# A hybrid MLA and NSA decoder block on one core: one quarter of the output projection runs without an attention stage, and the root's table, a query part and the small value copies change places

## The chip, the cores and the metric

The kernel runs on one core of a Trainium2 chip. The metric is device time in microseconds of a whole execution. The kernel before took 1056.49 us, the median of three runs (1056.43 to 1059.41).

## The reference

One decoder layer over 256 tokens of width 2048, in float32. From one input projection come the inputs of two groups of heads: 8 MLA heads (latent queries and keys, causal softmax attention) and 16 NSA heads. Each NSA head adds three attentions with learned gates: over compressed blocks of keys ("cmp"), over selected blocks ("slc") and over a window ("win"). Here there are so few tokens that all blocks are selected and the window holds everything. Then

```
y = concatenate([rmsnorm(y_mla, mla_out_norm_w), rmsnorm(y_nsa, nsa_out_norm_w)])
h = h + y @ w_o
n = rmsnorm(h, mlp_norm_w)
h = h + square(relu(n @ w_up)) @ w_down
return rmsnorm(h, final_norm_w)
```

## The kernel before, in words

**Split weights.** Matmuls run in a reduced float32 format, so each operand is split into a high and a low part, and a product is three matmuls. The weights stream from HBM in "chunks" of up to 1 MB into four `raw` buffers. ScalarE writes the high part (`w_hi`, L580, for the later chunks L587), VectorE the low part (`w_lo`, L872), into two buffers each; TensorE uses a chunk when its low part is there, and frees its buffer when it is through. Chunks 21 to 32 are, in turns, the compression's weights (21, 23, 25, 27) and those of the NSA queries (22, 24, 26, 28 to 32). Chunks 33 to 48 are `w_o`: 33 to 40 multiply the MLA heads' output, 41 to 48 that of the NSA heads. After them comes the MLP.

**Stages.** Attention is a software pipeline. `STEPS` has 48 steps: steps 0 to 7 are the MLA heads, and then each pair of NSA heads has five, slc, win, slc, win, cmp. In stage i, `slot(i)` on TensorE makes the scores of step i (`score`, L1579 to L1583 for MLA, L1600 and L1601 for a slc and win pair, which takes its scores in the slc stage). It transposes the probabilities of step i - 4 (L1618, L1613) and multiplies them by the values for step i - 5 (L1645, L1646, L1632). ScalarE's `slot` copies transposed probabilities (L688, L686), writes the finished head pair's output (L698 to L702) and takes exponentials of the stage before (L707, L708), two pairs of them if that was a slc stage. VectorE's masks scores (L1021), turns sums into weights and applies them (L1048 to L1052), and writes the output's low part (L873). GpSimd adds up squares of the outputs (L508) and makes the bias tables.
In stages 12, 22, 32 and 42 the compressed scores of four heads come as one "piece": TensorE's L1567 into PSUM bank 5, VectorE's two additions L1011 and L1012 out of it. The slc stage after it waits for the second addition (`cs_in`) before its own second pair of matmuls writes to that bank. In stage 17 TensorE sums the squares of the MLA outputs (L1550), VectorE and GpSimd make the root of it; for the NSA outputs this happens at the entry `norm_n`, where ScalarE makes the root (L750 to L752).

**The order.** `PLAN` is a list written out by a program, and each engine walks through it and does its part of each entry: `("q", (c, n))` is quarter n of chunk c on TensorE (in the output projection six matmuls of 512 columns), `("hi", ...)` and `("lo", ...)` are ScalarE's and VectorE's parts of splitting a chunk or a half of one, `("s", i)` is stage i, `("a", (n, t))` adds a finished piece of the projection to the residual (VectorE, L1108), `("c", i)` makes query part i ready: VectorE scales it (L1115), ScalarE copies the high part of two halves (L758), VectorE subtracts (L872). Parts 0 and 1 share one buffer, and VectorE starts stage 0 when both are ready. `("k", "small_values")` copies the compressed values to three places (L1155 to L1157). Before, in the output projection each quarter of chunks 33 to 43 is followed by one stage, and the quarters of a chunk come in the order 0, 2, 1, 3. The last stage is 52, followed by chunk 44's quarters and the entry `norm_n`.
Nothing is scheduled at run time: the order is PLAN's, and the engines meet at semaphores. SP issues the loads of the chunks in their order, each when the low part of the chunk four before is made.

Of the kernel before, what the change touches and what calls it, by code (L numbers as in the profile page):

```python
# [11 lines left out]
ACT = mybir.ActivationFunctionType  # L12
# [37 lines left out]
C_IN, B_IN, UQ_PE, UQ_NOPE, UKV_K, UKV_V, WO_M, WO_N, MLP0 = 0, 8, 16, 17, 19, 20, 33, 41, 49  # L50
CMP = (21, 23, 25, 27)
A_IN = (22, 24, 26, 28, 29, 30, 31, 32)
# [14 lines left out]
STEPS = [("mla", h, h, 0) for h in range(MH)]  # L67
for _u in range(MH, 16):
    _a = 2 * (_u - MH)
    STEPS += [("slc", _u, _a, 0), ("win", _u, _a, 1), ("slc", _u, _a + 1, 0), ("win", _u, _a + 1, 1), ("cmp", _u, _a, 2)]  # L70
NMLA = MH
LAG = 4
# [10 lines left out]
PLAN = [("hi", (CMP[0] + 1, 0)), ("lo", (CMP[0] + 1, 0)), ("keys", 0), ("hi", (CMP[0] + 1, 1)), ("lo", (CMP[0] + 1, 1)), ("keys", 1),  # L83
        ("k", "rotary")]
for _c in range(CMP[0], A_IN[3] + 1):
    PLAN += [("w", _c)]
    for _half in range(2):
        PLAN += [(part, (_c + 1, _half)) for part in ("hi", "lo") if _c > CMP[0]]
        PLAN += [("rope", _c - A_IN[0])] if _c - A_IN[0] in (0, 1) and _half == _c - A_IN[0] else []
        PLAN += [("k", ("gelu1", "gelu2")[_half])] if _c == A_IN[3] else []  # L90
    PLAN += [("k", "values")] if _c == A_IN[0] else []
    PLAN += [("m", _c - CMP[1])] if 0 <= _c - CMP[1] < 4 else []
    PLAN += {CMP[1]: [("k", "rotary_k"), ("k", "rows")], CMP[2]: [("c", 0)], CMP[3]: [("k", "gelu0")], A_IN[3]: [("k", "turn")]}.get(_c, [])
_s = 0
for _c in A_IN[4:]:
    PLAN += [("q", (_c, 0)), ("q", (_c, 1)), ("hi", (_c + 1, None))]
    PLAN += [("lo", (_c + 1, None)), ("k", "project"), ("c", 1)] if _s == 0 else []
    PLAN += [("s", _s), ("q", (_c, 2)), ("q", (_c, 3))] + [("lo", (_c + 1, None))] * (_s > 0) + [("s", _s + 1)]
    _s += 2
assert _s == NMLA  # L100
PLAN += [("k", "out"), ("s", NMLA), ("k", "small_values")]
_s = NMLA + 1
ASIDE = {6: [("c", 2)], 11: [("c", 3)]}


def _step(s):

    if s > len(STEPS) + LAG:
        return [("k", "norm_n")] if s == len(STEPS) + LAG + 2 else []
    return [("s", s)] + ASIDE.get(s - NMLA, [])  # L110


ORDER = (((0, "hi", 0), (1, "lo", 0), (1, "hi", 1), (2, "lo", 1)), ((0, "hi", 0), (0, "lo", 0), (1, "hi", 1), (2, "lo", 1)))
for _c in range(WO_M, WO_N + 4):
    for _n, _part in enumerate((0, 2, 1, 3) if _c != WO_N + 3 else (0, 1, 2, 3)):
        PLAN += [("q", (_c, _part))]
        if _n == 2 and (_c - WO_M) % 4 == 3:
            PLAN += [("a", ((_c - WO_M) // 4, 0))]
        PLAN += [(part, (_c + 1, half)) for at, part, half in ORDER[_c == WO_N + 3] if at == _n]
        PLAN += _step(_s)  # L120
        if _n == 3 and (_c - WO_M) % 4 == 3:
            PLAN += [("a", ((_c - WO_M) // 4, 1))]
        _s += 1
assert _s > len(STEPS) + LAG + 2


# [9 lines left out]
def build(nc, a, out):  # L136
    with ExitStack() as ctx:
        def seq(base, *specs):

            made = []  # L140
            for name, shape, dt in specs:
                made.append(nc.alloc_sbuf_tensor_at(name, shape, dt, offset=base))
                base += (4 * int(np.prod(shape[1:])) + 31) // 32 * 32
            return (*made, base)
# [40 lines left out]
        ident, wcols, ones, r1, r1q, rc, rm, rn, ssq, root_w, A_AT = seq(  # L185
            F_AT, ("ident", [P, P], F32), ("wcols", [P, NPRM], F32), ("ones", [P, 1], F32), ("r1", [P, TT], F32),
            ("r1q", [P, TT], F32), ("rc", [P, 4], F32), ("rm", [P, TT], F32), ("rn", [P, TT], F32),
            ("ssq", [P, 16], F32), ("root_w", [P, 4], F32))
# [52 lines left out]
        def bank(b, n=512, p0=0, p1=P):  # L241
            return ps[p0:p1, b, 0:n]

        def pairs(ap):

            return ap.rearrange("p (k t) -> p k t", k=2)

        def sems(*names):
            return [ctx.enter_context(nc.semaphore(n)) for n in names]
# [42 lines left out]
        rest_ok, sqrt_ok, sqrt_table, root_n = sems("rest_ok", "sqrt_ok", "sqrt_table", "root_n")  # L292
# [258 lines left out]
        def queries(part):  # L551

            high = (q2a, q2b)[part // 2][:, :, 2 * (part % 2):2 * (part % 2) + 2, :]
            return high, qfa[:, :, :] if part < 2 else qfb[:, part % 2, :, :]
# [10 lines left out]
        def _(act):  # L565
# [7 lines left out]
            def split_hi(c, half=None):  # L573
                act.wait_ge(raw_in[raw_slot(c)], 16 * loads(c))
                if half == 0 and c - SPLIT in FREED:
                    act.wait_ge(w_half, c - SPLIT - FREED[0] + 1)
                elif c >= SPLIT:
                    act.wait_ge(w_used, c - SPLIT + 1)
                w0, w1 = columns(c, half)
                act.activation(w_hi[:, split_slot(c), w0:w1], raw[:, raw_slot(c), w0:w1], ACT.Copy)\  # L580
                    .then_inc(half_hi if half == 0 else hi_done, 1)
# [134 lines left out]
            for kind, i in PLAN:  # L716
                if kind == "hi":
                    split_hi(*i)
                elif kind == "s":
                    slot(i)  # L720
                elif kind == "keys":
                    act.wait_ge(kv_t, i + 3)
                    act.activation(k2h[:, 2 * i:2 * i + 2, :], pairs(bank(i)), ACT.Copy).then_inc(k_hi, 1)
                elif kind == "rope":
                    act.wait_ge(qp_t, i + 1)
                    for e in range(2):
                        r = slice(64 * e, 64 * e + 64)
                        m = act.activation(qs[r, 2 * i:2 * i + 2, e, :], pairs(bank(2 + i, 512, 64 * e, 64 * e + 64)), ACT.Copy)
                    m.then_inc(qs_hi, 1)
                elif kind == "m":  # L730
                    act.wait_ge(kn_out, 4)
                    act.wait_ge(kv_t, 4)
                    act.activation(kh[:, 2 * i:2 * i + 2, :], knT[:, 2 * i:2 * i + 2, :], ACT.Copy).then_inc(kh_ok, 1)
                elif i == "rotary_k":
                    act.wait_ge(qp_t, 3)
                    act.activation(kpT[:, :], bank(6, T), ACT.Copy).then_inc(qp_out, 1)
                elif i == "values":
                    act.wait_ge(w_used, UKV_V + 1)
                    act.activation(v_sb[:, 1, :], flat[:, 3072:4096], ACT.Copy).then_inc(v_rest, 1)
                elif i == "gelu0":  # L740
                    act.wait_ge(w_used, CMP[3] + 1)
                    act.activation(h1b[:, :, :], ps[32:32 + 2 * NC, 4:6, 0:CMP_HID], ACT.Copy).then_inc(g_low, 1)
                elif i == "gelu1":
                    act.wait_ge(g_sum, 1)
                    act.activation(h1a[:, :, :], h1c[:, :, :], ACT.Square).then_inc(g_sq, 1)
                elif i == "gelu2":
                    act.wait_ge(g_in, 1)
                    act.activation(h1b[:, :, :], h1b[:, :, :], ACT.Tanh, scale=float(np.sqrt(2 / np.pi))).then_inc(g_th, 1)
                elif i == "norm_n":
                    act.activation(rc[:, 3:4], ones[:, :], ACT.Sqrt).then_inc(sqrt_table, 1)  # L750
                    act.wait_ge(ysum_ok, 2)
                    act.activation(rn[:, :], ssq[:, 8:10], ACT.Sqrt).then_inc(root_n, 1)  # L752
                elif kind == "c":
                    act.wait_ge(q_in, i + 1)
                    high, full = queries(i)
                    for e in range(2):
                        r = slice(64 * e, 64 * e + 64)
                        act.activation(high[r, e, :, :], full[r, :, :], ACT.Copy).then_inc(q_hi, 1)  # L758
# [1119 lines left out]
```

## Time and profile before

| | |
|---|---|
| median of three runs | 1056.49 us |
| lowest and highest | 1056.43, 1059.41 us |
| the profiled execution | 1055.03 us |
| its span, first to last instruction | 1053.2 us |
| granted TensorE clock, mean | 0.998 |
| TensorE matmul busy | 1036.9 us (98%) |
| VectorE, ScalarE, GpSimd busy | 636.6, 503.6, 98.3 us |

All times on the trace's axis count from the first instruction. TensorE's matmuls overlap, and the ends of their spans are modelled, so a busy engine is not an engine at its peak. Idle time is what lies between such spans. "L872" is line 872 of the kernel before.

### The profile page before, as it was taken

To read this page: it belongs to the slowest core of one execution; us is meant where nothing else is said; L and a number is where in the kernel's file an instruction comes from. 1 tells how busy PE (TensorE), PEld (TensorE's weight loads), DVE (VectorE), ACT (ScalarE), POOL (GpSimd) and SP (SyncE) were. 2 spreads that over 40 slices of the span, in tenths; PEclk is the share of its full clock that TensorE was granted. 3 is DMA by queue.
4 is the path that set the end of the run, shared out by engine and by line. 5 is a ranking of instruction groups with operands and counts; after the bars stand their busy time and mean duration, and the time that the engine had idled before them with its cause. 6 is when DMAs were issued, how large, how long until landed. Compare 5 with 4: busy or idle time off the path is not lost.

```text
span 1053.2 us, 14374 instructions
## 1 busy us (share of the span) xinstructions
PE 1036.9 (98%) x5627; PEld 896.5 (85%) x5627; DVE 636.6 (60%) x761; ACT 503.6 (48%) x630; POOL 98.3 (9%) x153
## 2 busy tenths in 40 slices
PE   8999999999999999999999999999999999999996
PEld 7889999888878888888888888888888888888885
DVE  4655985988855555555555456545554655655666
ACT  4655855877754643344334334333433433433434
POOL 2135110643200100000000000000000000000002
PEclk9999999999999999999999999999999999999999
DMA  9576672342335556665565556656565556655662
GB/s 329 179 202 200 211 240 85 121 150 93 119 114 173 188 171 195 199 194 177 190 196 195 182 183 196 198 183 183 193 199 183 185 190 199 190 177 192 198 200 80
DMA packets 89137, 190.42 MB, mean 181 GB/s; under 512 B 8758, under 2 KB 29964, under 8 KB 88716
## 3 DMA queue, kind: packets, MB, share of 16 engines
q1 hardware_dynamic: 88668, 189.41, 56.4%
q10 hardware_dynamic: 432, 0.52, 0.2%
q8 instruction: 23, 0.38, 0.1%
q14 instruction: 14, 0.11, 0.0%
HBM read 187.82 MB, written 2.10 MB: 180 GB/s over the span
## 4 chain that ended last, share of the span: by engine, by line
PE 94%; DVE 3%; ACT 2%; issue 1%; DMA 0%; DVEq 0%; ACTq 0%
PE ps L1788 23%; PE ps L1372 15%; PE ps L1373 15%; PE ps L1376 15%; PE ps L1791 12%; PE ps L1645 1%; PE ps L1618 1%; PE ps L1661 1%; DVE w_lo L872 1%; PE ps L1662 1%; PE ps L1665 1%; PE ps L1445 1%; PE ps L1646 1%; ACT w_hi L580 1%; PE ps L1496 1%
## 5 line engine op out<-in xcount | busy, mean ns | idle before, releaser
L872 DVE TENSOR_TENSOR w_lo<-raw,w_hi 128x2048 fp32r<-128x2048 f32 (+4 forms) x198 | 401.4, 2030 | 352.3 <-ACT w_hi L587 289.3
L587 ACT ACTIVATE w_hi<-raw 128x2048 fp32r<-128x2048 f32 x119 | 228.1, 1917 | 399.3 <-PE ps L1376 200.7
L1788 PE MATMUL ps<-xT,w_hi 128*128 128x512 f32 x1024 | 279.4, 394 | 0.0
L1788 PEld LDWEIGHTS ps<-xT,w_hi 128*128 128x128 f32 x1024 | 176.1, 189 | 24.2
L1791 PEld LDWEIGHTS ps<-xT,w_lo 128*128 128x128 f32 x1024 | 157.1, 189 | 21.7
L1372 PE MATMUL ps<-w_hi,hidT 128*128 128x512 f32 x448 | 174.7, 390 | 0.0
L1373 PE MATMUL ps<-w_lo,hidT 128*128 128x512 f32 x448 | 174.5, 390 | 0.0
L1791 PE MATMUL ps<-xT,w_lo 128*128 128x256 f32 x1024 | 163.0, 281 | 0.0
L1376 PE MATMUL ps<-w_hi,hidT 128*128 128x512 f32 x448 | 138.2, 390 | 0.0
L580 ACT ACTIVATE w_hi<-raw 128x1024 fp32r<-128x1024 f32 (+3 forms) x75 | 103.9, 1391 | 67.1 <-PE ps L1376 41.6
L1376 PEld LDWEIGHTS ps<-w_hi,hidT 128*128 128x128 f32 x448 | 84.1, 188 | 17.6
L1373 PEld LDWEIGHTS ps<-w_lo,hidT 128*128 128x128 f32 x448 | 84.1, 188 | 17.2
L1372 PEld LDWEIGHTS ps<-w_hi,hidT 128*128 128x128 f32 x448 | 84.1, 188 | 17.1
L549 POOL TENSOR_TENSOR h_sb<-h_sb,fw 128x1024 f32<-128x1024 f32 x2 | 6.2, 3114 | 676.5 <-ACT sink L823 676.5
L1372 PE MATMUL ps<-w_hi,yT 128*128 128x512 f32 x128 | 54.0, 422 | 2.2 <-DVE w_lo L872 2.2
L1373 PE MATMUL ps<-w_lo,yT 128*128 128x512 f32 x128 | 50.2, 392 | 0.0
L1372 PE MATMUL ps<-w_hi,xT 128*128 128x512 f32 x112 | 39.7, 355 | 0.0
L1376 PE MATMUL ps<-w_hi,yT 128*128 128x512 f32 x128 | 39.7, 392 | 0.0
L1373 PE MATMUL ps<-w_lo,xT 128*128 128x512 f32 x112 | 37.9, 349 | 0.0
L1661 PE MATMUL ps<-xT,w_hi 128*128 128x256 f32 x128 | 36.8, 287 | 0.6 <-DVE w_lo L872 0.6
L1662 PE MATMUL ps<-xT,w_hi 128*128 128x256 f32 x128 | 36.2, 283 | 0.0
L1665 PE MATMUL ps<-xT,w_lo 128*128 128x256 f32 x128 | 36.2, 283 | 0.0
(337 smaller groups left out, 1272.9 us busy)
## 6 DMA issues: line engine op xcount, KB each, us to landing
raw<-in_w_up SPq DMA_DIRECT2D x64, 1024.0 KB, 5.2
raw<-in_w_down SPq DMA_DIRECT2D x64, 1024.0 KB, 5.4
raw<-in_w_o SPq DMA_DIRECT2D x16, 1024.0 KB, 5.5
raw<-in_w_in SPq DMA_DIRECT2D x8, 1024.0 KB, 5.3
raw<-in_w_in SPq DMA_DIRECT2D x8, 816.0 KB, 4.4
raw<-in_w_in SPq DMA_DIRECT2D x6, 832.0 KB, 9.0
raw<-in_mla_w_uq SPq DMA_DIRECT2D x12, 256.0 KB, 4.7
raw<-in_mla_w_ukv SPq DMA_DIRECT2D x4, 512.0 KB, 4.8
```

Of the source, the lines that this page charges most:

```text
L580: act.activation(w_hi[:, split_slot(c), w0:w1], raw[:, raw_slot(c), w0:w1], ACT.Copy)\
L587: act.activation(w_hi[:, j % SPLIT, :], raw[:, j % RAW, :], ACT.Copy).then_inc(hi_done, 1)
L872: return dve.tensor_tensor(dst, src, high.bitcast(F32), ALU.subtract)
L1372: pe.matmul(o, stationary(0, b, t), w_hi[:, slot, w], start=first, stop=False)
L1373: pe.matmul(o, stationary(0, b, t), w_lo[:, slot, w], start=False, stop=False)
L1376: m = pe.matmul(o, stationary(1, b, t), w_hi[:, slot, b * width + n0:b * width + n1], start=False, stop=last)
L1445: m = pe.matmul(flat[:, LOW[t] + n0:LOW[t] + n1], of_x(part, 2 * c + b, t), w_part[:, split_slot(c), CW * b + n0:CW * b + n1], start=c == ...
L1661: pe.matmul(o, w_hi[:, s, w], xT[:, 0, k, :], start=k == 0 and f == 0, stop=False)
L1662: m = pe.matmul(o, w_hi[:, s, w], xT[:, 1, k, :], start=False, stop=False)
L1665: m = pe.matmul(o, w_lo[:, s, w], xT[:, 0, k, :], start=False, stop=k == KT - 1 and f == 1)
L1788: pe.matmul(both, w_hi[:, slot, 512 * b + P * f:512 * b + P * f + P], xT[:, :, k0 + b, :], start=start and b == 0, stop=False)
L1791: m = pe.matmul(ps[:, b0 + f, 0:T], w_lo[:, slot, 512 * b + P * f:512 * b + P * f + P], xT[:, 0, k0 + b, :], start=False, stop=stop and b ...
```

## The change

Four things in `PLAN`, and one instruction taken out of another entry:

- Query part 0 (`("c", 0)`) moves from ahead of chunk 26's products to behind the low part of chunk 30, ahead of `project` and query part 1.
- `small_values` moves from behind stage 8 to ahead of stage 4.
- Chunk 33's quarter 1, third in the order, has no stage behind it any more, so that `(33, 3)` follows at once. All stages from 11 on come one quarter later against the projection: stage 52 now stands between quarters 0 and 1 of chunk 44. The side entries that hang on a stage (query parts 2 and 3) move with it; those that hang on a quarter (the residual additions, the splits) don't.
- The small activation that makes ScalarE load the root's table leaves `norm_n` and becomes an entry of its own, behind stage 49.

```
-    PLAN += {CMP[1]: [("k", "rotary_k"), ("k", "rows")], CMP[2]: [("c", 0)], CMP[3]: [("k", "gelu0")], A_IN[3]: [("k", "turn")]}.get(_c, [])
+    PLAN += {CMP[1]: [("k", "rotary_k"), ("k", "rows")], CMP[3]: [("k", "gelu0")], A_IN[3]: [("k", "turn")]}.get(_c, [])
...
-    PLAN += [("lo", (_c + 1, None)), ("k", "project"), ("c", 1)] if _s == 0 else []
+    PLAN += [("lo", (_c + 1, None)), ("c", 0), ("k", "project"), ("c", 1)] if _s == 0 else []
+    PLAN += [("k", "small_values")] if _s == 4 else []
...
-PLAN += [("k", "out"), ("s", NMLA), ("k", "small_values")]
+PLAN += [("k", "out"), ("s", NMLA)]
...
-        return [("k", "norm_n")] if s == len(STEPS) + LAG + 2 else []
-    return [("s", s)] + ASIDE.get(s - NMLA, [])
+        return [("k", "norm_n")] if s == len(STEPS) + LAG + 1 else []
+    return [("s", s)] + ASIDE.get(s - NMLA, []) + [("k", "root_table")] * (s == len(STEPS) + 1)
...
-        PLAN += _step(_s)
+        spare = (_c, _n) == (WO_M, 2)
+        PLAN += [] if spare else _step(_s)
...
-        _s += 1
+        _s += 0 if spare else 1
...
+                elif i == "root_table":
+                    act.activation(rc[:, 3:4], ones[:, :], ACT.Sqrt).then_inc(sqrt_table, 1)
                 elif i == "norm_n":
-                    act.activation(rc[:, 3:4], ones[:, :], ACT.Sqrt).then_inc(sqrt_table, 1)
                     act.wait_ge(ysum_ok, 2)
```

## Rows read from the trace of the kernel before

**Rows 1.** The chain that ended last, its shares by engine, from the page.
```profile
PE 94%; DVE 3%; ACT 2%; issue 1%; DMA 0%; DVEq 0%; ACTq 0%
```

**Rows 2.** Waits of TensorE, 120 to 330 us: us in total, times, longest.
```profile
PE ps L1372 <- DVE w_lo L872: 2.2, 1, 2.2
PE ps L1618 <- ACT probT L688: 1.6, 1, 1.6
PE ps L1661 <- DVE w_lo L872: 0.6, 1, 0.6
PE ps L1618 <- DVE prob L1052: 0.4, 1, 0.4
```

**Rows 3.** Windows: span; PE, PEld, DVE, ACT, POOL busy; clock, DMA share, GB/s.
```profile
188.00:203.00 15.00, 13.45 (x76) 11.21 (x76) 14.53 (x46) 14.84 (x46) 12.96 (x28) 1.00 0.14 55
...
240.00:296.00 56.00, 56.00 (x315) 47.81 (x315) 46.37 (x139) 40.41 (x116) 15.55 (x12) 1.00 0.33 106
```

**Rows 4.** Timeline, VectorE, query part 0: start, us, instruction [idle before <-releaser].
```profile
136.10 0.68 DVE L1115 TENSOR_TENSOR qfa<-ps,rrow 128x512 f32<-128x512 f32 x1
137.48 1.40 DVE L872 TENSOR_TENSOR q2a<-qfa,q2a 64x512 fp32r<-64x512 f32 x2 [0.70 <-ACT q2a L758]
```

**Rows 5.** Timeline, stages 0 and 2: VectorE's scores, TensorE's first matmul of stage 2.
```profile
157.75 0.29 DVE L1021 CUSTOM_DVE_ANT_0 prob<-ps,mask 128x128 f32<-128x128 f32 x1 [0.15 <-DVE q2a L872]
...
161.79 0.22 PE L1579 MATMUL ps<-kh,qh 128*128 128x128 f32 x1
...
163.13 0.29 DVE L1021 CUSTOM_DVE_ANT_0 prob<-ps,mask 128x128 f32<-128x128 f32 x1 [3.37 <-PE ps L1583]
```

**Rows 6.** Timeline, VectorE, the last of the small value copies.
```profile
191.79 0.42 DVE L872 TENSOR_TENSOR vcmp<-h1a,vcmp 30x256 fp32r<-30x256 f32 x1
```

**Rows 7.** Timeline, stage 10's copy on ScalarE and stage 11's transposes.
```profile
195.99 0.47 ACT L688 ACTIVATE probT<-ps 128x384 f32<-128x384 f32 x1
196.51 0.55 PE L1618 MATMUL ps<-ident,prob 128*128 128x128 f32 x3 [1.55 <-ACT probT L688]
```

**Rows 8.** Timeline, from stage 52 to chunk 45.
```profile
303.49 0.28 PE L1632 MATMUL ps<-probR,vcmp 96*128 96x256 f32 x1
...
305.12 0.74 POOL L508 TENSOR_TENSOR sqacc<-sqacc,sq 128x256 f32<-128x256 f32 x1 [9.95 <-ACT sq L702]
...
306.35 0.50 PE L1550 MATMUL ps<-ones,sqacc 128*128 128x1 f32 x4
...
306.95 1.28 ACT L750 ACT_TABLE_LOAD   x1
...
307.17 0.15 DVE L1086 TENSOR_SCALAR ssq<-ps 128x2 f32<-128x2 f32 x1
...
308.36 0.19 ACT L752 ACTIVATE rn<-ssq 128x2 f32<-128x2 f32 x1
...
309.44 1.28 DVE L1108 SCALAR_TENSOR_TENSOR h_sb<-ps,rn,h_sb 128x1024 f32<-128x1024 f32 x1
...
311.90 0.50 PE L1372 MATMUL ps<-w_hi,yT 128*128 128x512 f32 x1 [2.19 <-DVE w_lo L872]
```

**Rows 9.** Timeline, VectorE, query part 2's subtractions.
```profile
208.62 1.40 DVE L872 TENSOR_TENSOR q2b<-qfb,q2b 64x512 fp32r<-64x512 f32 x2 [0.94 <-ACT q2b L758]
```

**Rows 10.** Timeline, stages 22 and 23: VectorE's queue and TensorE's second pair of scores.
```profile
226.03 1.22 DVE L872 TENSOR_TENSOR w_lo<-raw,w_hi 128x1024 fp32r<-128x1024 f32 x1
...
227.51 0.28 DVE L1011 TENSOR_TENSOR pc<-ps,cbias 128x120 f32<-128x120 f32 x1 [0.26 <-PE ps L1567]
227.83 0.28 DVE L1012 TENSOR_TENSOR pc<-ps,pc 128x120 f32<-128x120 f32 x1
...
229.46 0.40 PE L1600 MATMUL ps<-k2h,q2a 128*128 128x512 f32 x1
...
230.88 1.27 DVE L1108 SCALAR_TENSOR_TENSOR h_sb<-ps,rm,h_sb 128x1024 f32<-128x1024 f32 x1
```

**Rows 11.** Timeline, ScalarE's copy in stage 51.
```profile
301.64 0.38 ACT L686 ACTIVATE probR<-ps 96x256 fp32r<-96x256 f32 x1 [1.78 <-PE ps L1613]
```

## The prediction, written before the kernel with the change was run

> **What bounds the kernel now.** The chain of waits comes first: its line by engine is nearly all TensorE [rows 1]. So an edit is worth only what it takes from TensorE's stops or adds to them. The second view is the list of waits, cut to TensorE between 120 and 330 us: four stops, of 2.2, 1.6, 0.6 and 0.4 us [rows 2]. The diff reorders nothing outside this stretch, and TensorE's instructions are the same ones in another order. The granted clock is 1.00 in the windows of rows 3, so no term comes from the clock. The third view, those windows, says why TensorE stops where the MLA heads pass into the NSA heads: between 188 and 203 us ScalarE is busy 14.84 of 15.00 us and VectorE 14.53 [rows 3]. The fourth view, the timeline, gives each stop its place and what is queued around it; it carries all that follows.
>
> **The parts.** "Stage i" is `slot(i)`, a "quarter" one q entry of PLAN.
>
> *Query part 0, from ahead of chunk 26 to behind the low part of chunk 30.* On VectorE the block runs from 136.10 (the scaling) over two ScalarE copies to the end of its subtractions, 137.48 + 1.40 = 138.88: 2.8 us [rows 4]. The low parts of chunks 27 and 28 stand behind it, and chunk 28's is what TensorE waits for 0.6 us [rows 2]. Without the block they are ready over 2 us sooner, so this stop goes. I count 0.8 gained: 0.6 idle, and 0.2 for the drain and refill of the array, which an idle figure leaves out. Bounds 0.5 and 1.0.
> In its new place the block stands ahead of part 1's block and of stage 0's scores on VectorE. Those now start at 157.75; 2.8 later less the 0.8 gained is 159.75, and they are through 0.6 to 0.7 later, at 160.4. The first instruction of TensorE that waits for them is stage 2's first matmul, now at 161.79, then at 161.0: 0.6 us to spare. VectorE idles 3.37 us ahead of stage 2's scores at 163.13 [rows 5], and that takes up the lateness before the low part of chunk 31. So I take 0; with the cover gone (VectorE 1 us later still) it costs 0.4 to 1.5. GpSimd waits for part 0's halves before it makes the first two bias tables; they come about 5 us later than now, and are first read in stage 8, some 30 us on. The block issues no DMA, and SP has nothing queued on it.
>
> *The small value copies, from behind stage 8 to ahead of stage 4.* Three VectorE instructions, the longest of 0.42 us [rows 6], together 1.0. In the new place VectorE waits for TensorE's scores, as it does before stage 2 [rows 5]: cost 0, and 0.3 at most if that idle time has been used up. In the old place they free 1.0 us of VectorE, of which I count nothing, because its next instructions wait for ScalarE's output copies, and ScalarE's queue is full [rows 3]. Bounds 0 and 0.3 gained.
>
> *Quarter (33,3) straight behind (33,1), without stage 11 between.* Now stage 11's transposes wait until 196.51 for the copy that ScalarE starts at 195.99, idle for 1.55 us [rows 7]. ScalarE's order up to that copy is the same, so the copy comes when it does now (here and below times are those of before, less what was gained earlier). TensorE has one quarter more to do until then. From 303.49 to 306.35 it does one small matmul and two quarters [rows 8], so a quarter is 1.4 us. The stop shrinks by 1.4; 0.15 to 0.3 of it stay. From there on every stage comes at its old time, and the quarters are one ahead. Bounds 1.0 and 1.7.
> Beside it ScalarE splits the first half of chunk 35 ahead of stage 12 and no longer behind it, so stage 12's copy is 1.0 us later. TensorE needs that copy behind one quarter (1.4) and stage 13's scores: 0, up to 0.5 lost.
>
> *Stage 17.* Its stop of 0.4 us [rows 2] is for the weights of stage 15. Ahead of these VectorE has query part 2's subtractions, for which it waits 0.94 us for ScalarE [rows 9], and then a low part. In the new order this low part (1.22, as in rows 10) comes ahead of stage 14, partly into those 0.94. I count 0.4 gained, bounds 0 and 0.5.
>
> *Stages 22 and 23: a new stop.* In the new order the first residual addition and the low part of chunk 37's second half stand ahead of stage 22 on VectorE and no longer behind it. VectorE starts chunk 37's first low part at 226.03, as now, because query part 3 ahead of it hangs on ScalarE's copies. Then come 1.22 for that, 1.27 for the addition and 1.22 for the second low part; with 0.08 of overlap between them stage 22's piece starts at 229.50. Its second addition, which now starts at 227.83, starts 0.32 after the piece and takes 0.28: 230.1. TensorE's stage 23 waits for that before its matmul of 229.46 overwrites the bank [rows 10]. New stop: 0.7, bounds 0 and 1.0. By the same count stage 27's weights have 0.1 us to spare. The second pair of additions, at stages 38 and 39, meets no piece; I add 0 for both, and 0.5 to the upper bound.
>
> *The root's table, and the end.* ScalarE idles 1.78 us ahead of its copy in stage 51, with no split since the copy before [rows 11]. In the new order there is no split between stages 49 and 50 either, and the table load stands there: 1.28 us [rows 8] and a dummy of about 0.2. It just fits: cost 0, bound 0.3.
> The Trainium skill's page "ScalarE: Activation LUTs", section "What ACT_TABLE_LOAD costs", says that every switch of sets costs 2.66 us, a drain of 1.38 on top of the load. The load here ends at 306.95 + 1.28 = 308.23 and the root starts at 308.36 [rows 8], so this trace shows no such drain. By the page the copy of stage 50 would be 1.1 us late, and the gain smaller by about that.
> At the end, stage 52 has one quarter between it and the sum over features where it has two now. From the value matmul (303.49) to the end of GpSimd's addition (305.12 + 0.74) it is 2.4 us, and 0.25 more until the sum's matmul can start. Two quarters cover that; one leaves a stop of 1.15. Then, all counted from that value matmul: sum 2.65; VectorE's mean, which now starts 0.8 behind the sum, 3.45 to 3.6; the root, with no table in its way, 3.9; from the root's end (308.55) to the addition (309.44) 0.9, so 4.8; from there to chunk 45 (311.90) 2.45, so 7.25. Now it is 311.90 - 303.49 = 8.4 [rows 8]. Chunk 45 starts 1.15 sooner behind stage 52, where the quarter moved ahead would be worth 1.4: 0.25 is handed back. Bounds 0.6 back and 0.2 gained. Had the table stayed, it would be about 0.9 more.
>
> **Sum.** -0.8 - 1.4 - 0.4 + 0.7 + 0.25 = -1.65 us. The profiled execution takes 1055.03 (span 1053.2 and 1.8 around it): 1053.4 with the change. The median of the runs is 1056.49, 1.46 above the profiled one, and against it the forecast is 1054.8.
>
> **Rivals.**
> *More is gained: 1053.8.* Stage 23's stop doesn't come and the rest at stage 11 goes: -1.65 - 0.7 - 0.3 = -2.65. For it: the small copies leave VectorE 1.0 us, and VectorE is busy only 46.4 of 56 us between 240 and 296 [rows 3]. Against it: query part 3's wait for ScalarE takes any lead away ahead of stage 22.
> *The stop only moves: 1056.2.* Two engines are full at the passage [rows 3], so TensorE, a quarter ahead, runs into the next copies at stages 12 and 13; all 1.4 are lost, -0.25. Against it: the last MLA output is copied in stage 12, and ScalarE's work per stage falls.
> *Slower: 1059.7.* Additions and low parts ahead of stage 22 put VectorE behind, and it stays behind: every pair of scores waits for the masking of the pair before. The price is 0.7 us at eight pairs (stages 23 to 40), 5.6 in place of 0.7, so -1.65 + 4.9 = +3.25. It decides once VectorE's spare time per stage is gone. For it: in the window from 188 us there is none. Against it: the 9.6 us that VectorE has free between 240 and 296.
> *The change doesn't do what it says.* The moved table makes stage 50 late by all of 1.5 us: -0.15, 1056.3, in size the second rival. Against it: rows 11.
>
> **How the numbers follow.** 0.3%, 3.2 us, is about what a measurement of this kernel can tell from no change. The forecast gets 0.58 (its own range -0.7 to -2.7), more gained 0.19, the stop that moves or the late table 0.15, slower 0.08. Over 3.2 gained needs the first rival and the bound of another term: 0.11. Over 3.2 lost is nearly all of the slower one: 0.07. Within: 0.82. The range leaves out the slower rival and the far end of the first: 1052.8 to 1056.9.
>
> **What would show it.** TensorE's waits after: none for a low part at chunk 28; stage 11's under 0.4 us; none at stage 17; a new one of 0.7 for VectorE's piece inside stage 23's scores; about 1 us at the sum over features, for GpSimd; about 1.3 for chunk 45's low part. The table load stands ahead of stage 50's copy and nobody waits behind it. It is wrong if the transposes of stages 12, 13 or 50 wait, if stage 2 waits for VectorE, or if stops at stages 25 and 27 follow that of 23.

## The result, and the profile after

| | before | after |
|---|---|---|
| median, six runs of each on one chip | 1056.81 us | 1052.31 us |
| lowest and highest | 1056.43, 1059.41 us | 1051.88, 1052.99 us |
| ratio, 95% interval | | 0.9948 [0.9936, 0.996] |
| the profiled execution, its span | 1055.03, 1053.2 us | 1052.3, 1050.5 us |

The medians are 4.5 us apart where 1.65 were forecast, and 1052.31 lies below the range. The profiled executions are 2.7 us apart. That difference between 4.5 and 2.7 is the first thing to explain: over all comparisons 58 timed executions of the kernel before lie between 1056.28 and 1059.92 us, and the profiled one, at 1055.03, is shorter than each of them.

The waits of TensorE between 120 and 330 us in the trace of after (us in total, times, longest) answer to [rows 2]:

```profile
PE ps L1375 <- DVE w_lo L875: 1.3, 1, 1.3
PE ps L1553 <- POOL sqacc L510: 0.8, 1, 0.8
PE ps L1603 <- DVE pc L1015: 0.5, 1, 0.5
PE ps L1621 <- ACT probT L690: 0.2, 1, 0.2
```

Lines of after are two or three higher than those of before. All six places came as forecast, nearly to size. The stop for chunk 28's low part and that of stage 17 are gone; of the one at stage 11's transposes 0.17 us is left; the one at chunk 45 fell from 2.19 to 1.29; two are new, at the sum over features and in stage 23. The timeline of TensorE (start, us, instruction, idle before it and who ended it) has them, and answers to [rows 7, 8, 10]:

```profile
194.63 0.55 PE L1621 MATMUL ps<-ident,prob 128*128 128x128 f32 x3 [0.17 <-ACT probT L690]
...
227.84 0.50 PE L1603 MATMUL ps<-k2h,q2a 128*128 128x512 f32 x1 [0.52 <-DVE pc L1015]
...
304.38 0.61 PE L1553 MATMUL ps<-ones,sqacc 128*128 128x1 f32 x4 [0.76 <-POOL sqacc L510]
...
309.17 0.50 PE L1375 MATMUL ps<-w_hi,yT 128*128 128x512 f32 x1 [1.29 <-DVE w_lo L875]
```

ScalarE's timeline has the table load between stages 49 and 50, with the copy of stage 50 behind it waiting for TensorE alone; the copy in stage 51, which answers to [rows 11]; and the root, 0.75 us idle ahead of it and no table load:

```profile
295.97 1.28 ACT L752 ACT_TABLE_LOAD   x1
297.27 0.20 ACT L752 ACTIVATE rc<-ones 128x1 f32<-128x1 f32 x1
297.86 0.49 ACT L690 ACTIVATE probT<-ps 128x384 f32<-128x384 f32 x1 [0.39 <-PE ps L1621]
...
300.12 0.38 ACT L688 ACTIVATE probR<-ps 96x256 fp32r<-96x256 f32 x1 [1.78 <-PE ps L1616]
...
305.22 0.20 ACT L755 ACTIVATE rn<-ssq 128x2 f32<-128x2 f32 x1 [0.75 <-DVE ssq L1089]
```

The order of TensorE's instructions is known, so the same instruction can be found in both traces, and the difference of two starts tells what a stretch gained. In this way the 2.7 us of the two traces split up:

| stretch | forecast | before to after |
|---|---|---|
| head, up to the transpose of the rotary keys (126.70 and 125.92), which the change doesn't touch | 0 | -0.8 |
| query part 0, from there to the transpose of the compression's `h1a` (149.31 and 147.44) | -0.8 | -1.1 |
| stage 11 (its transposes at 196.51 and 194.63, a quarter ahead) | -1.4 | -1.4 |
| stage 17 | -0.4 | -0.5 |
| stage 23 | +0.7 | +0.8 |
| the end (chunk 45 at 311.90 and 309.17) | +0.25 | +0.25 |

Without the head this is -1.95 for -1.65. The parts that the prediction priced are right to 0.3 us. What it lacks isn't among them.

### The profile page after: what moved, and what is told of

It is laid out like the page before. It is cut to its first block, busy times and chain, and to the rows that moved or that the text cites. A ratio compares the mean times of both kernels' runs of the same rounds, so it can differ in the third digit from the quotient of the medians.

```text
span 1050.5 us, 14374 instructions
## 1 busy us (share of the span) xinstructions
PE 1036.0 (99%) x5627; PEld 895.4 (85%) x5627; DVE 635.6 (61%) x761; ACT 503.2 (48%) x630; POOL 92.6 (9%) x153
## 4 chain that ended last, share of the span: by engine, by line
PE 96%; DVE 2%; ACT 1%; DMA 0%; issue 0%; DVEq 0%; POOL 0%; ACTq 0%
PE ps L1791 23%; PE ps L1375 15%; PE ps L1376 15%; PE ps L1379 15%; PE ps L1794 12%; PE ps L1664 1%; PE ps L1665 1%; PE ps L1668 1%; PE ps L1648 1%; PE ps L1621 1%; PE ps L1448 1%; PE ps L1649 1%; PE ps L1501 1%; PE ps L1500 1%; PE ps L1499 1%; DMA x_sb<-in_x 0%
```

## The experiments

Each run is named by what it changes. "Before" is measured anew beside each set of runs: 1057.24 us for the first four, 1057.22 for the next four, 1056.97 for the last three.

### The kernel before, unchanged

> The kernel before once more, unchanged, to see how far two measurements of the same program differ and what a second trace of it shows. Theory A (the profiled execution of before was an ordinary one, the rest of the measured gain is chance of a measurement): ratio 1.000 within 0.001, median about 1056.5, and the four stops of TensorE between 120 and 330 us again 2.2, 1.6, 0.6, 0.4 us, 4.8 in all. Theory B (the profiled execution of before was a short one, and most executions of it stop longer in the stretch that the change reorders): the median is again near 1056.8 and the trace has a span over 1054.5 with more than 5.5 us of such stops. Theory C (the head of the program, its first 12 us, varies by about 0.8 us from load to load): the stretch behind the head keeps its length to 0.1 us, and the span moves only with the head.

1057.08 us, ratio 0.9994 [0.9984, 1.0003], span of the profiled execution 1057.3. That is theory B; something of theory C holds too, and the section on the hardware has it. This trace has a stop that [rows 2] doesn't have (waits of TensorE, 120 to 330 us):

```profile
PE ps L1372 <- DVE w_lo L872: 2.2, 1, 2.2
PE ps L1618 <- ACT probT L688: 1.6, 1, 1.6
PE ps L1645 <- ACT ysb L698: 1.1, 1, 1.1
PE ps L1661 <- DVE w_lo L872: 0.6, 1, 0.6
PE ps L1618 <- DVE prob L1052: 0.4, 1, 0.4
```

Followed back through the timelines of TensorE, ScalarE and GpSimd it is a chain over three engines:

```profile
197.72 0.67 PE L1645 MATMUL ps<-probT,v_sb 128*128 128x256 f32 x2 [1.05 <-ACT ysb L698]
```
```profile
197.19 0.38 ACT L698 ACTIVATE ysb<-ps 128x256 f32<-128x256 f32 x1 [1.13 <-POOL sqacc L508]
```
```profile
188.09 6.41 POOL L529 TENSOR_SCALAR cbias<-cdist 128x30 f32<-128x30 f32 x16
...
196.19 2.02 POOL L508 TENSOR_TENSOR sqacc<-sqacc,sq 128x256 f32<-128x256 f32 x2
```

GpSimd's 16 compressed bias tables take 6.41 us. In the trace on which I predicted they took less, and the sum of squares came in time for ScalarE:

```profile
188.48 5.33 POOL L529 TENSOR_SCALAR cbias<-cdist 128x30 f32<-128x30 f32 x16
...
195.51 1.79 POOL L508 TENSOR_TENSOR sqacc<-sqacc,sq 128x256 f32<-128x256 f32 x2
```

So the profiled execution of before was a short one, without this stop. Four further traces with the copies in their old place have it (the next three runs and the one with the copies back), and no timed execution of before is as short as that one. From stage 11's transposes to those of stage 12 it took 3.29 us there; with the stop it is 4.53 (194.71 to 199.24, in the trace of the next run). The stop costs 1.24 us.
A second thing differs. The windows of this run (span; PE, PEld, DVE, ACT, POOL busy; granted clock, DMA share, GB/s) show the clock at its lower level, 1.2 GHz, for 6.8 us just behind the two stops of 1.55 and 1.05 us:

```profile
192.00:196.00 4.00, 2.56 (x14) 1.90 (x13) 3.84 (x16) 3.97 (x13) 3.95 (x10) 1.00 0.00 0
196.00:200.00 4.00, 2.83 (x12) 2.25 (x13) 3.48 (x4) 2.81 (x9) 3.86 (x5) 0.84 0.00 0
200.00:206.00 6.00, 6.00 (x23) 5.34 (x22) 3.84 (x11) 3.55 (x13) 1.52 (x3) 0.54 0.00 0
206.00:212.00 6.00, 6.00 (x35) 5.12 (x34) 3.77 (x16) 4.52 (x13) 3.85 (x3) 1.00 0.79 303
```

TensorE is busy throughout from 200 to 206 and does 23 matmuls where it does 35 in the 6 us behind. These are not the same matmuls, so the price of the drop is taken further down from one stretch in several traces.
The mean granted clock of each timed execution is on record as well, and it sorts the 63 of the kernel before (11 of this run, 52 measured beside the runs): 20 have 0.994 and take 1058.7 to 1059.9 us, 34 have 0.996 and take 1056.3 to 1057.7, nine have 0.997 or 0.998 and take 1056.2 to 1056.9. Every trace also has the lower level at the very end, behind TensorE's last matmul, where it costs nothing; those with no other drop have a mean of 0.997 to 0.999. A mean of 0.996 or less so tells of a drop in between; 0.997 can be either, as the trace of the table alone has it with a drop of 3.4 us.

### Query part 0 alone

```
-    PLAN += {CMP[1]: [...], CMP[2]: [("c", 0)], CMP[3]: ...
+    PLAN += {CMP[1]: [...], CMP[3]: ...
-    PLAN += [("lo", (_c + 1, None)), ("k", "project"), ("c", 1)] if _s == 0 else []
+    PLAN += [("lo", (_c + 1, None)), ("c", 0), ("k", "project"), ("c", 1)] if _s == 0 else []
```

> Only query part 0 is moved, to behind the low part of chunk 30. My sum had 0.8 us gained here, and the trace after shows about 1.1 from 126 to 149 us. Theory A: 0.8 to 1.1 us faster than before, ratio 0.9990 to 0.9992, the stop for a low part at chunk 28 gone and no new one in stages 0 to 8. Theory B (this part carries more than its term in most executions): 2 us or more faster, ratio under 0.998.

1054.89 us, ratio 0.9967 [0.9955, 0.998]. Chunk 28's stop is gone and nothing in stages 0 to 8 waits in its place, as forecast. The trace gives 1.1 us for it, the medians 2.35, which is theory B by the number. Its trace has the stops of 1.55 and 1.06 and no drop of the clock, and that is how the price of a drop can be read: see the section on the hardware. Five of its six executions have a mean clock of 0.998, where most of before have 0.996 or less: the drops have become rarer, though all stops but the first of 0.6 us are still there. Why, no run shows.

### The quarter without a stage alone

```
-        return [("k", "norm_n")] if s == len(STEPS) + LAG + 2 else []
+        return [("k", "norm_n")] if s == len(STEPS) + LAG + 1 else []
...
-        PLAN += _step(_s)
+        spare = (_c, _n) == (WO_M, 2)
+        PLAN += [] if spare else _step(_s)
...
-        _s += 1
+        _s += 0 if spare else 1
```

> Only the quarter without a stage; the root's table stays in norm_n and stands, as before, between the last split and the root. By my count: -1.4 at stage 11, -0.4 at stage 17, +0.7 at stage 23, and at the end 0.25 handed back plus 0.9 for the table that is in the way: 0.0 to -0.2 us, ratio 0.9998 to 1.0000. Rival (the table hides behind the wait for GpSimd's sum, since that sum is now late): the end costs 0.25 alone and the whole gives -0.9 us, ratio 0.9992. Theory B: this part carries 2 us or more, ratio under 0.998.

1055.02 us, ratio 0.9966 [0.9952, 0.9979]: 2.2 us gained where I had expected 0.0 to 0.2, or 0.9 by the rival. In its trace stage 11's stop is down to 0.2 and stage 17's is gone, stage 23's is 0.5, the one at the sum over features 0.8, all as in after. At chunk 45 it is 1.6 with the table in its old place, 1.3 without: there the table costs 0.3, and not the 0.9 that I had written: TensorE and VectorE now wait for GpSimd's sum, and most of the load fits beside that wait. The stop of 1.1 for GpSimd's sum is still there; but it stands alone now, with 0.2 ahead of it in place of 1.55, and the clock doesn't drop; none of the five executions has a mean clock under 0.997. The stops alone make 0.55 of the 2.2 (-1.4, -0.5, +0.8, and +0.25 and +0.3 at the end); the rest is likely the drop that is missing.

### The root's table alone

```
+    return [("s", s)] + ASIDE.get(s - NMLA, []) + [("k", "root_table")] * (s == len(STEPS) + 1)
...
+                elif i == "root_table":
+                    act.activation(rc[:, 3:4], ones[:, :], ACT.Sqrt).then_inc(sqrt_table, 1)
                 elif i == "norm_n":
-                    act.activation(rc[:, 3:4], ones[:, :], ACT.Sqrt).then_inc(sqrt_table, 1)
```

> Only the load of the root's table is moved to behind stage 49. Now the table ends at 308.25 and the sums are ready at 307.32, so the root comes 0.9 us sooner, and with it the addition, the low part of chunk 45 and TensorE: -0.9 us, ratio 0.9991, the stop of 2.2 us there 1.3. Rival (the load holds up ScalarE's copy of stage 50 or the splits behind it, by 1.1 us or more): no gain, 0 to +0.5 us, and a new stop of the transposes of stage 50 or 51. Theory B: 2 us or more, ratio under 0.998.

1055.96 us, ratio 0.9984 [0.9974, 0.9994]. Chunk 45's stop falls from 2.2 to 1.3 and nothing waits in stages 50 and 51. In this order the move is worth 0.9: two quarters cover GpSimd's sum here, so the table is what comes last. Its trace also has both stops at stage 11, and the clock at 1.2 GHz for 3.4 us behind them.

### The small value copies alone

```
+    PLAN += [("k", "small_values")] if _s == 4 else []
...
-PLAN += [("k", "out"), ("s", NMLA), ("k", "small_values")]
+PLAN += [("k", "out"), ("s", NMLA)]
```

> Only the small value copies are moved, to ahead of stage 4. The traces taken since show a stop that the profiled execution of before did not have: GpSimd makes its 16 compressed bias tables beside them in 6.4 us (in that one execution and in the one after the change in 5.3), its sums of squares come 1.1 us later, ScalarE's output copy waits for them and TensorE for that, 1.05 us at stage 11; and where this stop follows that of 1.55 us, the granted clock shows a dip to half of 3.4 or 6.8 us behind it. Theory A (the copies on VectorE are what slows GpSimd's tables; moving them pays through GpSimd, not through VectorE's queue): 16 tables in 5.3 us, no stop for ScalarE's output copy, no dip, and the median 1.2 to 3 us under before, 1054 to 1055.5. Theory B (the copies cost nothing, as I predicted, and GpSimd's time is chance): 6.4 us of tables again, the stop of 1.05 us is there, ratio 0.9997 to 1.0003.

1055.96 us, ratio 0.9981 [0.9972, 0.999], in 11 executions from 1053.94 to 1056.9. The tables take 5.31 us, and the waits of TensorE are those of [rows 2] again, without the 1.1. So this move, for which I had counted nothing, takes the stop away. The median gains 1.3. The executions fall into two groups: six with a mean clock of 0.996 take 1055.96 us and more, five with 0.997 or 0.998 take 1054.88 and less. The profiled execution, one of the longer ones, has the clock at its lower level for 3.4 us elsewhere, behind the stop of 2.18 us at chunk 45:

```profile
308.00:312.00 4.00, 1.82 (x9) 1.17 (x7) 3.25 (x7) 2.41 (x4) 0.00 (x0) 0.96 0.00 0
312.00:316.00 4.00, 4.00 (x12) 3.17 (x13) 3.21 (x2) 0.00 (x0) 0.00 (x0) 0.61 0.74 229
316.00:320.00 4.00, 4.00 (x19) 3.31 (x18) 0.00 (x0) 0.78 (x1) 0.00 (x0) 1.00 0.94 295
```

### The kernel after with the copies back in their old place

```
-    PLAN += [("k", "small_values")] if _s == 4 else []
...
-PLAN += [("k", "out"), ("s", NMLA)]
+PLAN += [("k", "out"), ("s", NMLA), ("k", "small_values")]
```

> The changed kernel with the small value copies back in their old place behind stage 8; the other three edits stay. Theory A (see the kernel with that edit alone): GpSimd's 16 tables take 6.4 us, the stop for ScalarE's output copy is back with 1.05 us, and since the 1.55 us stop ahead of it is only 0.2 here, no dip of the clock: 1.1 to 1.3 us slower than the changed kernel, about 1053.5, ratio to before near 0.9968. Theory B: as the changed kernel, 1052.3, ratio 0.9955.

1053.75 us, ratio 0.9965 [0.9952, 0.9979]: 1.4 above after, and its shortest execution (1053.09) is above the longest of after (1052.99). The tables take 6.41 us and the stop is back, 1.06 us, with no drop of the clock. With the run before, this shows that the copies' place decides on the stop, in either setting. It doesn't show how.

### After with chunk 45's low part ahead of the root

```
-... ((0, "hi", 0), (0, "lo", 0), (1, "hi", 1), (2, "lo", 1)))
+... ((0, "hi", 0), (0, "lo", 0), (1, "hi", 1), (1, "lo", 1)))
```

> The changed kernel with the low part of chunk 45's second half ahead of norm_n on VectorE and no longer behind the residual addition. It is computed while VectorE waits for the sum over features. If TensorE's 1.3 us stop ahead of chunk 45 is the chain root, addition, low part, then 1.22 us of the chain go and the mean comes up to 0.35 us later: 0.8 us faster than the changed kernel, 1051.5, the stop 0.4 to 0.5. Rival (the stop is set by the addition alone, which frees the PSUM banks, so that the low part was hidden): no difference, 1052.3.

1051.65 us (1051.3 to 1052.21), ratio 0.9946 [0.9933, 0.996], the lowest median of all. Its executions overlap with those of after, so the 0.65 between the two medians is not clear of the spread; the stop of 1.29 us that fell to 0.48 is. VectorE idled ahead of the mean of the squares; now it makes the second low part there, and chunk 45 waits 0.5 us for the residual addition where it waited 1.3 for the low part (VectorE's and TensorE's timelines):

```profile
304.70 1.23 DVE L875 TENSOR_TENSOR w_lo<-raw,w_hi 128x1024 fp32r<-128x1024 f32 x1 [0.77 <-ACT w_hi L582]
305.85 0.15 DVE L1089 TENSOR_SCALAR ssq<-ps 128x2 f32<-128x2 f32 x1
```
```profile
308.56 0.47 PE L1375 MATMUL ps<-w_hi,yT 128*128 128x512 f32 x1 [0.48 <-DVE h_sb L1111]
```

### The same, and chunk 37's second low part behind stage 22

```
-... for at, part, half in ORDER[_c == WO_N + 3] if at == _n]
+... for at, part, half in ORDER[1 if _c == WO_N + 3 else 2 if _c == WO_M + 3 else 0] if at == _n]
```

with a third row in `ORDER`, `((0, "hi", 0), (1, "lo", 0), (1, "hi", 1), (3, "lo", 1))`.

> As the kernel before in this list, and the low part of chunk 37's second half comes behind stage 22 on VectorE (behind quarter 3 of chunk 36). Stage 22's piece then starts 1.2 us sooner and TensorE's stop of 0.5 us (0.7 from start to start) in stage 23's scores goes: 0.5 to 0.8 us faster than the kernel before in this list, about 1050.9. Rival (VectorE's queue is full there, so the low part or the next weights are late in their turn): the stop moves to chunk 37's third quarter or to stage 27, and the time is the same, 1051.5, or more.

1051.72 us, ratio 0.9947 [0.9933, 0.996]: no gain over the run before. Stage 23's stop of 0.5 is gone, and one of 0.6 stands at the transposes that follow, for weights that VectorE applies:

```profile
239.47 0.52 PE L1622 MATMUL ps<-ident,prob 128*128 128x128 f32 x3 [0.55 <-DVE prob L1056]
```

VectorE has as much to do as before, and TensorE waits for it at a later place. That is the rival in kind; it had named chunk 37's third quarter or stage 27 for the place. That the one stop is the other one moved is read from their order and not tested further.

### What makes the tables late

The 16 tables are not slower one and all. The trace gives the shortest, the median and the longest of the 16 (ns), here for the first trace of before and then for the second:

```profile
L529 POOL TENSOR_SCALAR cbias<-cdist x16: 290/298/531, 188.5 to 193.4; 128x30 f32<-128x30 f32 x16
```
```profile
L529 POOL TENSOR_SCALAR cbias<-cdist x16: 290/320/1181, 188.1 to 193.3; 128x30 f32<-128x30 f32 x16
```

A single table, the last, takes 1.18 us. It starts at 193.3. VectorE's timeline has a subtraction with both inputs in SBUF that starts ahead of it and ends with it:

```profile
193.11 1.23 DVE L872 TENSOR_TENSOR w_lo<-raw,w_hi 128x1024 fp32r<-128x1024 f32 x1
```

In the first trace the last table started at 193.4 and the subtraction at 193.58: the table was ahead, and took 0.39 us.
The fork between the two traces lies one instruction earlier. Ahead of the subtraction VectorE writes the output's low part (L873), again with two tiles of SBUF to read, and the 15th table meets it, 0.07 us behind its start in the first trace and 0.09 in the second. In the first trace the write is the longer one, 0.55 us, and the table takes its 0.29; in the second the write takes 0.48 and the table 0.55, and so the last table comes 0.2 us behind the start of the subtraction (VectorE's timeline and the table alone, first trace, then second):

```profile
193.10 0.55 DVE L873 SCALAR_TENSOR_TENSOR yT<-ysb,wcols,yT 128x256 fp32r<-128x256 f32 x1
L529 POOL TENSOR_SCALAR cbias<-cdist x1: 291/291/291, 193.2 to 193.2; 128x30 f32<-128x30 f32 x1
```
```profile
192.71 0.48 DVE L873 SCALAR_TENSOR_TENSOR yT<-ysb,wcols,yT 128x256 fp32r<-128x256 f32 x1
L529 POOL TENSOR_SCALAR cbias<-cdist x1: 548/548/548, 192.8 to 192.8; 128x30 f32<-128x30 f32 x1
```

Theory C of the next three runs says that VectorE's long subtraction holds the last table off until it ends, and that the copies only bring the two together. Theory D says that the copies slow the tables as such.

**Before, with GpSimd's three memsets ahead of the last table.**

```
                     for h in range(NH):
+                        if h == NH - 1:
+                            for e in range(2):
+                                pool.memset(vpad[:, :, :, 2 * DK * e:2 * DK * e + DK], 0.0)
+                            pool.memset(pcs[...], 0.0).then_inc(v_zero, 1)
                         m = pool.tensor_scalar(cbias[:, h // 2, :, h % 2, :], ...)
                     m.then_inc(cb_ok, 1)
-                    for e in range(2):
-                        pool.memset(...)
...
```

> The kernel before, with one thing moved on GpSimd: its three memsets (about 1.17 us in all) stand ahead of the last of the 16 compressed bias tables instead of behind it; the small value copies stay in their old place. In the traces with the copies there, 15 tables take 0.29 to 0.55 us and the last takes 1.18, from 193.3 to 194.5 in the run of before, beside VectorE's low part of 1.23 us from 193.11. Theory C (VectorE's long subtraction holds GpSimd's last table off until it ends; the copies only make the tables 0.2 to 0.3 us too late to slip in ahead of it; memsets are not held off): the last table takes about 0.3 again, GpSimd's block ends about 0.85 us sooner, the stop at the value matmul of stage 11 shrinks from 1.1 to 0 to 0.3, gain 0.8 to 1.2 us plus rarer clock drops: 1055.0 to 1056.4 where before is at 1057.2. Theory D (the copies slow the tables as such): the block stays 1.1 us late, the 1.1 stop stays, no change.

1056.06 us (1054.04 to 1057.55), ratio 0.9985 [0.9975, 0.9995]. The copies are in their old place, and the stop of 1.1 is gone all the same. The memsets run beside VectorE's subtraction (193.99 to 195.22) at their usual length, and the last table is short. The 2.2 us stop at chunk 45 is still there, and six of the 12 executions have a mean clock of 0.996 and take 1056.8 us and more, the others 1055.3 and less:

```profile
188.97 5.26 POOL L533 TENSOR_SCALAR cbias<-cdist 128x30 f32<-128x30 f32 x15
194.17 0.99 POOL L531 MEMSET vpad<- 128x512 f32 x2
195.10 0.18 POOL L532 MEMSET pcs<- 128x96 f32 x1
195.24 0.29 POOL L533 TENSOR_SCALAR cbias<-cdist 128x30 f32<-128x30 f32 x1
```

**After, with one table made twice, 17 instructions for 16.** The first table is also made again at the end.

```
-                    for h in range(NH):
+                    pool.tensor_scalar(cbias[:, 0, :, 0, :], cdist[:, :, :], SLOPE[0], None, ALU.mult).then_inc(once, 1)
+                    for h in (*range(1, NH), 0):
+                        if h == 0:
+                            pool.wait_ge(once, 1)
...
```

> The kernel after, in which GpSimd makes the first compressed bias table twice, so 17 instructions of about 0.3 us in place of 16; the value copies are not there. Its 16th table started at 191.5 and ended 191.8, VectorE's low part runs from 191.69 to 192.91. Theory C (held off by the subtraction): the 17th table starts at 191.8 to 191.85 and takes about 1.15 us; GpSimd's sum is 1.1 us late, of which 0.13 is spare, and TensorE stops about 1.0 us at stage 11's value matmul: 1.0 to 1.3 us slower than after, 1053.3 to 1053.7. Theory D (only the copies contend): the extra table costs GpSimd 0.3 us, TensorE 0.0 to 0.3: 1052.3 to 1052.7.

1053.49 us, ratio 0.9961 [0.9948, 0.9975]: 1.2 us above after, for an instruction of 0.3. The last table took 1186 ns beside VectorE's subtraction of 1.22 us from 193.02, GpSimd's sum was late, and TensorE stopped:

```profile
L534 POOL TENSOR_SCALAR cbias<-cdist x1: 1186/1186/1186, 193.2 to 193.2; 128x30 f32<-128x30 f32 x1
```
```profile
197.62 0.67 PE L1651 MATMUL ps<-probT,v_sb 128*128 128x256 f32 x2 [1.11 <-ACT ysb L703]
```

There are no copies in this stretch, so theory D can't explain it. Nor is it the wait that the edit puts ahead of the last table: the table before it ends at 193.25, and the last one starts at 193.21.

**After with the copies back, and the memsets ahead of the last table.** The two edits shown above for these, on the kernel after.

> The kernel after with the value copies back in their old place (1053.75 us when measured) and the three memsets ahead of the last table. Theory C: the tables no longer meet VectorE's low part except for the last, which comes as that ends; GpSimd's sum comes 0.7 to 0.8 us sooner, the stop of 1.06 shrinks to 0.2 to 0.4: about 1053.0 (1052.7 to 1053.2). Theory D: 1053.75, stop unchanged.

1053.33 us (1052.24 to 1054.15), ratio 0.9963 [0.9949, 0.9976]. Its trace (span 1050.4) has neither the long table nor the stop, and the same four waits as after. That is theory C, by the trace. The times can't tell: the five executions spread over 1.9 us and overlap with those of the run with the copies back alone (1053.09 to 1054.33), and their median is 1.0 above after, just beyond the 1053.2 that I had given as the upper end. The one trace doesn't say what the longer ones hold; their mean clock is 0.997 to 0.999.

## Why the prediction was wrong

**The steps that held.** Place by place the forecast and the traces agree (the table above): chunk 28's stop went with nothing behind it, stage 11's shrank by the quarter of 1.4, stage 17's went, stage 23 got its new one, chunk 45 handed 0.25 back, and the table's new place cost nothing. Query part 0 gave 1.1 for 0.8, just beyond its bound of 1.0. By the Trainium skill's page "ScalarE: Activation LUTs", section "What ACT_TABLE_LOAD costs", stage 50's copy would have been late by the drain of 1.38; in the trace of after the activation starts at 297.27, 0.02 behind the load's end, and that copy waits 0.39 for TensorE.

**The step that failed** is this one: "In the old place they free 1.0 us of VectorE, of which I count nothing", with bounds 0 and 0.3. I looked for who waits for VectorE's results. What mattered is who is held up by VectorE while it works. Alone, the move gained 1.3 us; taken back, it cost 1.4. In the old place the copies leave it to a few hundredths of a microsecond whether GpSimd's last table comes ahead of VectorE's low part or behind its start, and five of the six traces with the copies there and the old order of the memsets have the table 0.2 us behind, 6.40 or 6.41 us for the block. Then the low part holds it off for its whole length, the sum of squares is 1.1 us late, ScalarE's output copy waits 1.13 and TensorE 1.05: 1.24 from stage to stage. Without the copies the block took 5.31 in each of the four traces. The margin is thin even so, 0.2 us in after (the last table at 191.5, the low part at 191.69), and one more table uses it up. What moves the table relative to the low part is small: from the first table to the last it is 4.9 us in after and 5.2 in the second trace of before, where the tables beside the copies and beside the write of L873 take longer.
The Trainium skill's page "SBUF — State Buffer", section "Who interferes with whom", has the rule: a VectorE instruction with two SBUF inputs contends with a GpSimd instruction that reads SBUF, not with one that only writes, the ports that the two share are an exclusive lock, and the order of issue decides who blocks. The traces agree: 1.18 for 0.3 beside 1.23, the memsets unchanged at 0.99, and a table ahead of the subtraction at 0.39. That VectorE is held off in its turn shows in 0.07 us at most, 0.55 for 0.48 at L873.

**What I took the sum against.** I wrote that the profiled execution is 1.46 below the median, and carried the difference over as if it were a constant around the kernel. In it was a stop that this one execution lacked, and the change takes that stop away. Counted in, -1.95 and -1.24 make -3.2 of the 4.5.

**The rest, 1.3 us,** is about the price of a drop of the clock, and there, most likely, a second step failed: "so no term comes from the clock", because it was 1.00 in [rows 3]. The drops are found behind long stops only: at stage 11 in two of the three traces that have both 1.55 and 1.05 there, at chunk 45 in two of the five with 2.2 there, and in none of the seven traces whose longest stop in these stretches is 1.6 or shorter, with no pair at stage 11. The mean clock of the timed executions says the same of more of them:

| kernels | executions with a mean clock of 0.996 or less |
|---|---|
| before (both stops at stage 11, 2.2 at chunk 45) | 54 of 63 |
| query part 0 alone (the same stops) | 1 of 6 |
| the table alone (both stops at stage 11) | 3 of 9 |
| the copies alone; the memsets first (2.2 at chunk 45) | 12 of 23 |
| the seven with neither, after among them | 0 of 36 |

The median execution of before is one of 0.996, with a drop; of after's six, five have 0.998 or more and one 0.997. With the 1.6 us that a drop of 3.4 us costs (see the last section) the sum is -4.8 for the measured -4.5. It doesn't close for all: the eight executions of before at 0.998, without such a drop, take 1056.2 to 1056.9, some 1 us more than after's times and the 3.2 counted above. That microsecond stays open: no trace of such an execution was taken, and the start of the program varies by more than that from trace to trace.

The rivals: more was gained, as in the first, but not for its reasons, since stage 23's stop came and 0.17 of stage 11's stayed. The others had no part in it.

## What to carry to other kernels

Profile the kernel before more than once before taking a sum against it, above all where its profiled time lies outside the other runs: the difference is a place in the trace. When instructions are moved on VectorE, lay GpSimd's queue beside it and look for GpSimd instructions that read SBUF and start within a few tenths of a VectorE instruction with two SBUF inputs; a memset there is a harmless filler. A stop of TensorE can cost more than its idle time: of the kernels here, those with neither the pair of stops nor the one of 2.2 us have no execution with a mean clock under 0.997. Compare the mean clock of the timed executions before leaving the clock out of a sum; one trace at 1.00 doesn't speak for them.

## What the runs showed of the hardware

- **An all-or-nothing collision.** 0.2 us decide on 1.1 us: a GpSimd table of 0.3 us that starts 0.2 us behind VectorE's subtraction takes 1.18. 16 tables of 128x30 take 5.3 us or 6.4, and nothing between was seen in ten traces with that block unchanged.
- **The clock after a stop.** The lower level is 1.2 GHz, the upper 2.4 (0.50 and 1.00 as a share). From stage 11's transposes to stage 17's it is 17.38 us in the first trace of before (one stop, clock 1.00), 18.62 with the second stop and clock 1.00 (part 0 alone), 20.23 with the second stop and 3.4 us at 1.2 GHz (table alone), 21.82 with 6.8 us (before again). So 3.4 us at the lower level cost 1.6 and 6.8 us cost 3.2. In the last comparison the kernel before has executions at 1056.3 to 1057.7 and at 1058.8 to 1059.9 and none between, and those of the upper group all have a mean clock of 0.994; the trace with the 6.8 us, also 0.994, has the longest span of all, 1057.3.
- **The head varies.** Up to the transpose of the rotary keys the 13 traces take 125.3 to 127.2 us, at the same order of instructions and with no cause among the changes. For a gain of a microsecond two spans can't be compared without taking this out.
